# The depthwise convolution of the FFN on VectorE and ScalarE instead of TensorE

## The edit

The tap matmuls, the diagonals and the tile `f_pre` are gone. The two parts of a block are projected into PSUM banks 0 and 1, and 2 and 3; the halo columns go to bank 4. `f_V` reads the 1,024 columns of a part from PSUM: ScalarE writes w1*v + b to an f32 tile, and VectorE adds w0*v and w2*v, shifted by a column each way, with one-column instructions at the edges. The f32 tiles are `f_x1` and `f_z`, which the layer norm uses later. GELU reads SBUF, and the product is a plain VectorE multiplication. `f_U` and `f_V` are issued one after the other for each block, without the offset of one block.

```diff
--- before.py
+++ after.py
@@ -889,9 +889,7 @@
         wd = sb("f_wd", [128, 22, D], BF16)
         hT = sb("f_hT", [128, 22, 1024], BF16)
         wu = sb("f_wu", [128, 2, 2, 8, 128], BF16)
-        pre = sb("f_pre", [128, 2, 2, 1026], BF16)
-        dg = sb("f_dg", [128, 2, 6, 128], BF16)
-        Ab = sb("f_A", [128, 2, 512], BF16)
+        Ab = sb("f_A", [128, 1024], BF16)
         gbt = sb("f_gb", [128, 4, D], F32)
         X1 = sb("f_x1", [128, 2, D], F32)
         Z = sb("f_z", [128, 2, D], F32)
@@ -916,48 +914,51 @@
             for half in range(2):
                 h0 = half * 1024
                 load_u(0)
-                memset("pool", pre[:], 0.0, B_pre)
 
                 def f_U(j, half=half, h0=h0):
                     s = j % 2
                     if j + 1 < 22:
                         load_u(j + 1)
-                    for part in range(2):
-                        ch = part * 22 + j
-                        for tap in range(3):
-                            act(dg[:, s, part * 3 + tap, :], ident_f[:], AF.Identity, [B_const], [B_dg[s]], scale=fconv_fm[:, tap, ch:ch + 1])
+                    htok = 1024 if half == 0 else 1023
                     for part in range(2):
                         for g in range(2):
-                            bk = g
+                            bk = 2 * part + g
                             for kc in range(8):
                                 mm(ps[:, bk, :], wu[:, s, part, kc, :], xx[:, kc, h0 + g * 512:h0 + (g + 1) * 512], kc == 0, kc == 7,
                                    [B_wu[s], B_xx[half * 2 + g]], [PB[bk]])
-                            cp("act" if (g + part) % 2 == 0 else "dve", pre[:, s, part, 1 + g * 512:1 + (g + 1) * 512], ps[:, bk, :], [], [PB[bk], B_pre[s]])
-                        htok = 1024 if half == 0 else 1023
-                        hcol = 1025 if half == 0 else 0
                         for kc in range(8):
-                            mm(ps[:, 2, 0:2], wu[:, s, part, kc, :], xx[:, kc, htok:htok + 2] if half == 0 else xx[:, kc, htok - 1:htok + 1], kc == 0, kc == 7,
-                               [B_wu[s], B_xx[htok // 512], B_xx[(htok - 1) // 512]], [PB[2]])
-                        cp("dve", pre[:, s, part, hcol:hcol + 1], ps[:, 2, 0:1] if half == 0 else ps[:, 2, 1:2], [], [PB[2], B_pre[s]])
-
-                def f_V(j):
-                    s = j % 2
+                            mm(ps[:, 4, 2 * part:2 * part + 2], wu[:, s, part, kc, :], xx[:, kc, htok:htok + 2] if half == 0 else xx[:, kc, htok - 1:htok + 1],
+                               kc == 0, kc == 7, [B_wu[s], B_xx[htok // 512], B_xx[(htok - 1) // 512]], [PB[4]])
+
+                def f_V(j, half=half):
                     for part in range(2):
                         ch = part * 22 + j
-                        for g in range(2):
-                            bk = 3 + g
-                            if part == 1:
-                                bk = 5 + g
-                            for tap in range(3):
-                                mm(ps[:, bk, :], dg[:, s, part * 3 + tap, :], pre[:, s, part, g * 512 + tap:g * 512 + tap + 512], tap == 0, tap == 2,
-                                   [B_dg[s], B_pre[s]], [PB[bk]])
-                            if part == 0:
-                                act(Ab[:, g, :], ps[:, bk, :], AF.Gelu_apprx_tanh, [B_const], [PB[bk], B_A[g]], bias=fconv_fm[:, 3, ch:ch + 1])
-                            else:
-                                stt(hT[:, j, g * 512:(g + 1) * 512], ps[:, bk, :], fconv_fm[:, 3, ch:ch + 1], Ab[:, g, :], ALU.add, ALU.mult,
-                                    [B_const, B_A[g]], [PB[bk], B_hT])
-
-                pipeline(22, [f_U, f_V], oldest_first=False)
+                        w0 = fconv_fm[:, 0, ch:ch + 1]; w1 = fconv_fm[:, 1, ch:ch + 1]; w2 = fconv_fm[:, 2, ch:ch + 1]; bb = fconv_fm[:, 3, ch:ch + 1]
+                        v = ps[:, 2 * part:2 * part + 2, :].rearrange("p a b -> p (a b)")
+                        PBv = [PB[2 * part], PB[2 * part + 1]]
+                        t0 = X1[:, part, :]; t1 = Z[:, part, :]
+                        Bt0 = B_x1[part]; Bt1 = B_z[part]
+                        hv = ps[:, 4, 2 * part:2 * part + 1] if half == 0 else ps[:, 4, 2 * part + 1:2 * part + 2]
+                        act(t0, v, AF.Identity, [B_const], PBv + [Bt0], bias=bb, scale=w1)
+                        stt(t1[:, 1:1024], v[:, 0:1023], w0, t0[:, 1:1024], ALU.mult, ALU.add, [B_const, Bt0], PBv + [Bt1])
+                        if half == 0:
+                            cp("dve", t1[:, 0:1], t0[:, 0:1], [Bt0], [Bt1])
+                        else:
+                            stt(t1[:, 0:1], hv, w0, t0[:, 0:1], ALU.mult, ALU.add, [B_const, Bt0], [PB[4], Bt1])
+                        stt(t0[:, 0:1023], v[:, 1:1024], w2, t1[:, 0:1023], ALU.mult, ALU.add, [B_const, Bt1], PBv + [Bt0])
+                        if half == 0:
+                            stt(t0[:, 1023:1024], hv, w2, t1[:, 1023:1024], ALU.mult, ALU.add, [B_const, Bt1], [PB[4], Bt0])
+                        else:
+                            cp("dve", t0[:, 1023:1024], t1[:, 1023:1024], [Bt1], [Bt0])
+                        if part == 0:
+                            act(Ab[:], t0, AF.Gelu_apprx_tanh, [Bt0], [B_A[0]])
+                        else:
+                            tt("dve", hT[:, j, :], t0, Ab[:], ALU.mult, [Bt0, B_A[0]], [B_hT])
+
+                for j in range(22):
+                    f_U(j)
+                    f_V(j)
+
 
                 def f_a(t8, half=half):
                     t_ = half * 8 + t8
```

## What the kernel has to compute

```python
def dwconv_centred(x, w, b):          # CONV_W = 3, each channel for itself
    T = x.shape[1]
    pad = CONV_W // 2
    xp = jnp.pad(x, ((0, 0), (pad, pad), (0, 0)))
    y = xp[:, 0:T] * w[0] + b
    for j in range(1, CONV_W):
        y = y + xp[:, j:j + T] * w[j]
    return y

def conv_ffn(x, w_ffn_up, ffn_conv_w, ffn_conv_b, w_ffn_down):
    u = dwconv_centred(x @ w_ffn_up, ffn_conv_w, ffn_conv_b)
    return (jax.nn.gelu(u[..., :D_FF]) * u[..., D_FF:]) @ w_ffn_down

x = layer_norm(DEEPNORM_ALPHA * x + conv_ffn(x, ...), ln2_g, ln2_b)
```

## Baseline

| | before |
|---|---|
| time, median of 2 (lowest to highest) | 8660.13 us (8625.26 to 8695.0) |
| the profiled execution: time, span | 8452.06 us, 8450.5 us |
| TensorE busy | 5553.6 us (66%) |
| VectorE busy | 2962.2 us (35%) |
| ScalarE busy | 3224.9 us (38%) |
| projection matmuls of the FFN (`ps<-xx,f_wu`) | 6336, 1023.8 us |
| tap matmuls (`ps<-f_pre,f_dg`) | 1584, 363.2 us |
| making the diagonals (`f_dg`, ScalarE) | 792, 317.8 us |
| copies to `f_pre` on VectorE, on ScalarE | 226.0 us, 152.7 us |
| product into `f_hT` (VectorE) | 264, 198.3 us |

### One profiled run, no edit

One profiled execution on the slowest core, in us unless ns is written; L12 is line 12 of the kernel. 1 busy time (PEld: TensorE's weight loads), 2 busy tenths in 40 slices (PEclk: granted clock), 3 DMA queues, 4 the chain that ended last, 5 costly groups with the idle time before them and its releaser, 6 DMA issues. The chain is left out here.

```text
span 8450.5 us, 109576 instructions; the slowest of 8 cores (8416.2 to 8450.5 us)
## 1 busy us (share of the span) xinstructions
PE 5553.6 (66%) x35154; PEld 3006.6 (36%) x35154; DVE 2962.2 (35%) x6260; ACT 3224.9 (38%) x6355; POOL 409.1 (5%) x394
## 2 busy tenths in 40 slices
PE   1563756386378964747575959893655665786988
PEld 0332434232133422434342424341333443333433
DVE  3344131233223344552413332334354232343333
ACT  0452645312432413536453244231444564224332
POOL 0001010000110000010100000000001000000000
PEclk9866878588689986768786979996667887898999
DMA  2101001032432211000000132111000000113121
GB/s 40 41 25 34 6 29 51 25 90 87 157 116 82 58 60 34 11 19 1 19 21 19 32 127 59 59 51 62 22 6 19 19 1 21 33 60 113 51 63 55
DMA packets 277425, 396.73 MB, mean 47 GB/s; under 512 B 48384, under 2 KB 167296, under 8 KB 276864
## 3 DMA queue, kind: packets, MB, share of 16 engines
q1 hardware_dynamic: 276864, 389.72, 15.3%
HBM read 298.93 MB, written 90.73 MB: 46 GB/s over the span
## 5 line engine op out<-in xcount | busy, mean ns | idle before, releaser
L194 PE MATMUL ps<-xx,f_wu 128*128 128x512 bf16 (+1 forms) x6336 | 1023.8, 313 | 411.8 <-DMA f_wu<-wscr 215.6
L207 ACT ACTIVATE c_PT<-ps,negc 128x1024 bf16<-128x1024 f32 x768 | 855.0, 1113 | 324.0 <-PE ps L192 218.7
L194 PEld LDWEIGHTS ps<-xx,f_wu 128*128 128x128 bf16 x6336 | 499.2, 98 | 968.7 <-issue 454.9
L192 PE MATMUL ps<-c_VA,c_PT 128*128 128x129 bf16 x6144 | 665.8, 237 | 201.4 <-DVE c_ha L211 193.8
L194 PE MATMUL ps<-c_QT,c_KT 128*128 128x512 bf16 x1536 | 654.2, 433 | 100.3 <-ACT c_PT L207 89.9
L192 PEld LDWEIGHTS ps<-c_VA,c_PT 128*128 128x128 bf16 x6144 | 515.7, 106 | 440.2 <-issue 310.1
L194 PE MATMUL ps<-xx,e_wg 128*128 128x512 bf16 x2304 | 535.8, 391 | 98.2 <-ACT e_sg L207 59.9
L225 DVE CAST f_pre<-ps 128x512 bf16<-128x512 f32 (+1 forms) x528 | 226.0, 428 | 1012.2 <-PE ps L194 553.5
L194 PE MATMUL ps<-f_wd,f_hT 128*128 128x512 bf16 x2112 | 483.3, 386 | 28.3 <-DVE f_z L216 19.3
L197 PE MATMUL ps<-ident_f,a_xh 128*128 128x128 f32 x384 | 93.2, 424 | 519.3 <-ACT a_xh L207 519.3
L216 DVE TENSOR_TENSOR e_M<-ps,e_sg 128x512 f32<-128x512 f32 x288 | 199.2, 692 | 624.7 <-PE ps L194 461.4
(11 more groups left out here) (188 smaller groups left out, 8385.6 us busy)
## 6 DMA issues: line engine op xcount, KB each, us to landing
f_wu<-wscr SPq DMA_DIRECT2D x220, 256.0 KB, 2.7
a_xt<-x SPq DMA_DIRECT2D x48, 512.0 KB, 3.3
e_xt<-x SPq DMA_DIRECT2D x48, 512.0 KB, 4.9
x1s<-e_zh SPq DMA_DIRECT2D x48, 512.0 KB, 3.6
f_x<-x1s SPq DMA_DIRECT2D x48, 512.0 KB, 4.0
y<-f_z SPq DMA_DIRECT2D x48, 512.0 KB, 2.9
stg<-w_in SPq DMA_DIRECT2D x44, 512.0 KB, 4.1
stg<-w_up SPq DMA_DIRECT2D x44, 512.0 KB, 4.2
```

The source lines that it names most:

```text
L192: S.op("pe", lambda e: e.matmul(out, lhsT=lhsT, rhs=rhs, start=start, stop=stop, skip_group_check=True), reads=R, writes=W)
L194: S.op("pe", lambda e: e.matmul(out, lhsT=lhsT, rhs=rhs, start=start, stop=stop), reads=R, writes=W)
L207: S.op("act", lambda e: e.activation(out=out, in_=in_, func=func, **kw), reads=R, writes=W)
```

## Expected

The prediction took a loop alternating between VectorE and ScalarE, with TensorE waiting, to bound the FFN step. Loop 40, exposed tail 36, staging 20 and clock 20 gave about +115 us on 8660: 8765 us, range 8655 to 8890.

## Timing with the edit

Change in run time: +2.3%.

| | before | after |
|---|---|---|
| time, median (lowest to highest) | 8674.02 us (8452.02 to 8932.34), 10 runs | 8764.93 us (8629.32 to 8888.21), 11 runs |
| ratio after to before | | 1.0229, 95% interval 1.017 to 1.0288 |
| span of the profiled execution | 8450.5 us | 8635.6 us |

The kernel became 2.3% slower; the interval, 1.7 to 2.9%, leaves open whether by more than 2%. In some executions of any of these kernels the cores of one die run at a lower clock; the ratios leave those out, which is why 1.0229 is more than the quotient of the medians.

A forecast was written before the change was run, and what follows sets the result against it.

The forecast's parts named there:

- the 2% up to which the prediction gave its 0.68: Whole kernel: time after the change within 2% of before, chance 0.68; slower by over 2% had 0.27, faster 0.05.
- The loop through GELU: FFN step: VectorE chains, GELU of part 0, scaling pass of part 1 and product alternate, 10.3 us against 10.00.
- The step for all halves alike: FFN loop: TensorE's 7.5 us fit despite four single-buffered banks; each of 132 steps 0.3 us longer, 40 us in all.
- The clock: TensorE pauses in every step; a dip to half speed would cost a step 1.5 us, perhaps 20 us in all.
- Tail and staging: Last chain exposed before each down projection, about 6 us x 6 = 36; casts sharing ScalarE's queue during first weights, about 20.
- The other side: FFN loop: chains overlap more than read, GELU hidden behind VectorE's work; step 8.5 us, about 8490 us in all.

## Afterwards

### Why the prediction was right in its number, and which step of it failed

The forecast was a small loss: 8765 us, 105 above the 8660 of the kernel before, and 8764.93 was measured. The direction holds; that the number was hit is luck. The terms add up to 116 us, which would be 8776, and compared like with like the kernel lost more: the spans of the two profiles differ by 185.1 us, and the ratio is 1.0229. Its interval, 1.017 to 1.0288, reaches to both sides of the 2% up to which the prediction gave its 0.68. A step of the prediction failed, and it was covered in part by an error the other way.

**The main cause.** Most of the measured loss comes from one wait that guards a shared PSUM bank. Each of the two parts of a block puts its two halo columns into bank 4, and waits are set per bank, so reading part 0's column waits for part 1's halo matmuls. In the second halves that read stands in the middle of VectorE's chain: VectorE waited 1.36 us there where TensorE's clock was full and 3.05 us where it was low, the projection banks came free late, and the three second halves grew from 673.7 to 839.8 us. With a bank for each part and nothing else changed the wait was 0.17 us, the second halves took 699.4 us, and the kernel 1.0111 of the time before (1.0042 to 1.018) instead of 1.0229. With the bank still shared, but the halo read moved to the end of the chain, the step fell as well, from a mean of 12.3 to 12.5 us to one of 10.2 to 10.5, and one run took 8501.66 us. The Trainium skill, "PSUM — Partial Sum Buffer", in the section "PSUM bank collisions raise a hardware error", says to guard PSUM by bank and 32-partition quadrant, not by address; so the guard could not simply be dropped, and no run here tries it. In its summary of rules the same page of the Trainium skill advises a different bank for reading while matmuls run; that is the edit that brought the wait from 3.05 us to 0.17 here.

**The loop through GELU: right.** The prediction said that the time of the taps, put at 2.4 us a step (the rows give 5169.74 - 5167.14 = 2.60), would be eaten by a loop, ScalarE's GELU of part 0 ahead of the scaling pass of part 1, with a step of 10.3 us instead of 10.00. The trace shows that order with waits of 2.35 us of VectorE for ScalarE, and 10.16 us in the first halves. With the scaling pass issued first the step there fell to 8.61, which shows the loop. The 1,024-column two-operation instruction was put at 1.28 us and took 1.28. The Trainium skill, "PSUM — Partial Sum Buffer" under "Engine vs sequencer instructions", says that ScalarE's queue is strictly first in, first out; the trace agrees: the scaling pass starts as the GELU ends (5202.23 + 1.06 against 5203.19), though its banks had been full since before the GELU began.

**The step for all halves alike: wrong.** This is the step that failed: the four projection banks are single-buffered, but TensorE's 7.5 us fit into the loop, so every half has the same step, 0.3 us above the old one. It looked at banks 0 to 3 only. Bank 4 ties TensorE to the loop. In the first halves the halo read is the last of the chain, VectorE waited 0.17 us at it in most steps, and the step was 10.16 us. In the second ones the step was 11.34 us even where the matmuls waited for ran at full clock: 1.34 above the old step, 88 us over 66 steps, where 20 had been allowed. The wait is not alone in its loop, for GELU and the scaling pass lie in it too: with the scaling pass issued first and the bank still shared the second halves took 693.8 us, not 839.8. So the prediction had one link of the loop and missed the other.

**The clock: too small.** It was put at 20 us, with 1.5 us for a step at half speed. In the second halves the granted clock was 0.85 to 0.86 (before 0.99). In 40 of 66 steps the low clock fell on the 24 matmuls for which VectorE waited, and the step took 13.03 instead of 11.34 us: 1.69 x 40 = 68 us. In the other steps it cost nothing. These 68 us hung on the wait at the bank: with a bank for each part the clock was still 0.90 to 0.98, and the step stayed at 10.23 us in all second halves.

**Tail and staging.** The exposed chain at the end of a half was put at 36 us: TensorE's wait for `f_hT` rose from 8.7 to 50.4 us over six halves, 42 more. The staging of weights was put at +20 us; the very first half became 31.4 us shorter, so that this error hid part of the big one. Why it became shorter stays open. The last 24 us of the 185 lie outside the projection and convolution stretches, 1.7 to 5.1 us in each of the seven stages before, between and after these, and were not traced further.

**The other side.** Overlapping chains with a step of 8.5 us and 8490 us in all were named as the way to be wrong. The kernel as changed does not do this. With the scaling pass first and the bank shared, one run took 8400.8 us. With both the separate banks and the scaling pass first, the step was 8.3 us and the kernel took 0.9846 of the time before (0.9779 to 0.9914): taking the convolution off TensorE gains here, once neither the bank nor the queue order holds it back.

### What to carry to other kernels

Before work moves from the engine that sets the pace to others, follow each PSUM bank and each in-order queue once around the loop, the small ones too: two columns per part in a shared bank cost this kernel 140 us. Place a read that waits for late work at the end of its chain, or give it its own bank, and issue the pass on which another engine waits ahead of one that only the last step needs. Here a low clock of TensorE cost time only where another engine waited for the matmuls on which it fell; ask first which wait made TensorE pause.

### What the runs showed that I had not expected

The same chain of instructions, in the same number and with the same busy time (154.4 and 154.2 us of VectorE), took 239.8 us in one half and 281.1 in the other, by the place of one 0.22 us instruction. And the granted clock alone told little: at 0.90 a half took 232.7 us with separate banks, at 0.94 one with the shared bank took 239.8; and with the shared bank a spell at half clock cost a step 1.69 us or nothing, by the matmuls on which it fell.
